# A gated delta-rule layer on eight cores: block inverses of 16x16 solved in a batch, gate rows moved by DMA, three merges in place of six levels

## The edit

The inverses of the 16x16 diagonal blocks are no longer built by levels. The diagonal blocks of four chunks (4 chunks, 4 heads and 8 blocks along the diagonal, so 128 blocks of 16x16) are written to DRAM by 8 DMAs (one for each group of 16 partitions, in pieces of 16 elements) and loaded with one whole block of 256 elements in each of the 128 partitions, solved by 15 steps of a multiply and a reduction on VectorE, stored, and read back by 8 DMAs for each pair of chunks. Three merges (16 to 32, 32 to 64, 64 to 128) follow on TensorE, in seven steps for each pair. The first batch (chunks 0 to 3) is solved before the pairs start, the second (chunks 4 to 7) in pieces between the steps of the first pair. The rows of the gates, before spread by ScalarE copies and TensorE, go through DRAM and come back broadcast over the partitions by DMA; the decay of four chunks is then one activation of 128x2048. The products of keys for all chunks stand between the last projections. The z projection moves ahead of the "kv" ones, four of the ScalarE count passes move into the first pair, and the selection into the third; some semaphores are merged. Removed level code is in the listing above and left out here.

```diff
+        STEPS = 7
         RECUR = [[(0, "ks")], [(0, "vn")], [(0, "ds")], [(1, "ks")], [(1, "vn")], [(1, "ds")], []]
-        PREPARE = [[(-1, "b")], [(0, "a")], [(0, "u"), (1, "s")], [(0, "b")], [(1, "a")], [(1, "u"), (2, "s")], []]
-        PREPARE_FIRST = [[], [(-2, "b")], [(-1, "b"), (0, "a")], [(0, "u"), (1, "s")], [(0, "b")], [(1, "a"), (1, "u")],
-                         [(2, "s")]]
+        PREPARE = [[], [0], [], [], [1], [], []]
+        FIRST = [[0], [1], [], [2], [3], [], []]
         PAIRS = NT // 2
 
 
-        def delta_pairs(pre, level_x, rec):
+        def delta_pairs(pre, step_x, rec):
 
             for p in range(PAIRS):
-                for l in range(LEVELS):
-                    level_x(p, l)
-                    for x, piece in RECUR[l] if p else ():
+                for i in range(STEPS):
+                    step_x(p, i)
+                    for x, piece in RECUR[i] if p else ():
                         rec(2 * p - 2 + x, piece)
...
+                    for c in FIRST[i] if p == 0 else [2 * p + 2 + x for x in PREPARE[i]]:
+                        if c < NT:
+                            pre(c, "b")
...
+                dve.transpose(row_T[:, 0, :], gate(G_CUM)).then_inc(gate_v, 1)
...
+            dve.transpose(row_T[:, 1, :], gate(G_BRK)).then_inc(gate_v, 1)
...
+        B_OUT = 64
+
+        def kk_bank(c):
+            return bank((4, 5, 7, 6)[c % 4])
+
         def pre_dve(dve, step, c, piece):
             if piece == "u":
-                dve.wait_ge(d_exp, c + 1)
-                dve.wait_ge(d_pre, 3 * c + 3)
+                dve.wait_ge(d_exp, c // BATCH + 1)
+                dve.wait_ge(d_kk, c + 1)
+                if c % 2 == 0:
+                    landed = 16 * (c // 4 + 1)
+                    dve.wait_ge(g_moved if c // 2 % 2 else b_moved, (G_MOVED if c // 2 % 2 else B_OUT) + landed)
+                if c == OWN:
+                    dve.wait_ge(own_kept, 1)
                 for h in range(H4):
-                    ins = dve.scalar_tensor_tensor(out=upper[c % 4][:, hcol(h)], in0=bank(7)[:, hcol(h)],
-                                                   scalar=gate(G_RK, c)[:, h:h + 1], in1=decayT[c][:, hcol(h)],
+                    ins = dve.scalar_tensor_tensor(out=upper[:, c, hcol(h)], in0=kk_bank(c)[:, hcol(h)],
+                                                   scalar=gate(G_RK, c)[:, h:h + 1], in1=upper[:, c, hcol(h)],
                                                    op0=ALU.mult, op1=ALU.mult)
                 step(ins)
-                dve.tensor_tensor(upper[c % 4], upper[c % 4], bank(5), ALU.mult).then_inc(d_upper, 1)
+                dve.tensor_tensor(upper[:, c, :], upper[:, c, :], beta_rows[c // 2 % 2][:, c % 2, :], ALU.mult
+                                  ).then_inc(d_upper, 1)
...
+        SOLVE_AT = {(0, 0): (1, 3), (0, 2): (3, 6), (0, 4): (6, 9), (0, 5): (9, 13), (1, 0): (13, BASE)}
+
+        def low_dve(dve, step, k, q0=1, q1=BASE):
+
+            if q0 == 1:
+                dve.wait_ge(low_moved, LOW_MOVED * (k + 1))
+                dve.wait_ge(inv_zero, 3 * k + 1)
+            for q in range(q0, q1):
+                step(dve.scalar_tensor_tensor(out=low_part[:, 0:q, 0:q], in0=low_inv[:, 0:q, 0:q], scalar=-1.0,
+                                              in1=low[:, 0:q, q].unsqueeze(1).broadcast_to([P, q, q]), op0=ALU.mult,
+                                              op1=ALU.mult))
+                ins = dve.tensor_reduce(low_inv[:, 0:q, q], low_part[:, 0:q, 0:q], AX.X, ALU.add)
+                if q < BASE - 1:
+                    step(ins)
+                else:
+                    ins.then_inc(low_done, 1)
 
         def delta_dve(dve, step):
             def pre(c, piece):
                 pre_dve(dve, step, c, piece)
 
...
+            def turned(p):
+
+                dve.wait_ge(inv_back[p % 2], INV_BACK * (p // 2 + 1))
+                if p == 1:
+                    dve.wait_ge(raw_done, QU + 1)
                 for x in range(2):
                     c = 2 * p + x
...
+                    dve.transpose(inv[c % 4], invT[c]).then_inc(d_invx, 1)
+
+            def step_x(p, i):
+                if p == 2 and 1 <= i <= SELECT_PARTS:
+                    selected_dve(dve, step, i - 1)
+                if (p, i) == (0, 0):
+                    turned(0)
+                if (p, i) in SOLVE_AT:
+                    low_dve(dve, step, 1, *SOLVE_AT[p, i])
+                if i == 4 and p + 1 < PAIRS:
+                    turned(p + 1)
+                for x in range(2):
+                    c = 2 * p + x
+                    if i == 1:
+                        dve.wait_ge(d_dx, n_merge(p, 0, x))
+                        for at in range(0, P, 2 * BASE):
+                            ins = dve.tensor_scalar(blocks(invT[c], at, BASE, at + BASE),
+                                                    blocks(bank(2 * x + 1), at, BASE, at + BASE), -1.0, None, ALU.mult)
+                        ins.then_inc(d_invt, 1)
+                        dve.wait_ge(d_invt, n_two(p, 0, x))
+                        dve.transpose(inv[c % 4], invT[c]).then_inc(d_invx, 1)
+                    elif i == 3:
+                        dve.wait_ge(d_dx, n_merge(p, 1, x))
+                        for at in range(0, P, 4 * BASE):
+                            ins = dve.tensor_scalar(blocks(invT[c], at, 2 * BASE, at + 2 * BASE),
+                                                    blocks(bank(2 * x + 1), at, 2 * BASE, at + 2 * BASE), -1.0, None,
+                                                    ALU.mult)
+                        ins.then_inc(d_invt, 1)
+                    elif i == 6:
+                        dve.wait_ge(d_dx, n_merge(p, 2, x))
+                        dve.tensor_scalar(blocks(invT[c], 0, HALF_P, HALF_P), top(bank(2 * x))[0:HALF_P, :, :], -1.0,
+                                          None, ALU.mult).then_inc(d_inv, 1)
 
...
         def pre_act(act, c, piece):
-            if piece == "s":
+            if piece == "a":
+
+                cs = slice(BATCH * c, BATCH * (c + 1))
                 if c == 0:
...
+                    act.wait_ge(g_moved, G_MOVED)
+                    act.wait_ge(gate_s, 9)
+                for t in range(BATCH * c, BATCH * (c + 1)):
+                    for h in range(H4):
+                        ins = act.activation(upper[:, t, hcol(h)], upper[:, t, hcol(h)], ACT.Relu, scale=-1.0,
+                                             bias=gate(G_CUM, t)[:, h:h + 1])
                 ins.then_inc(d_dif, 1)
                 act.wait_ge(d_dif, c + 1)
-                act.activation(decayT[c], growb[c], ACT.Exp, scale=-1.0).then_inc(d_exp, 1)
+                act.activation(upper[:, cs, :], upper[:, cs, :], ACT.Exp, scale=-1.0).then_inc(d_exp, 1)
             elif piece == "b" and c < OWN:
                 act.wait_ge(d_pre2, 2 * c + 1)
                 if c >= 4:
@@ -1107,14 +1144,22 @@
             def pre(c, piece):
                 pre_act(act, c, piece)
 
-            def level_x(p, l):
+            def step_x(p, i):
+                if p == 0 and i < CUTS_LATE:
+                    cut_act(act, CUTS - CUTS_LATE + i)
                 for x in range(2):
...
+                    if i in (0, 2):
+                        act.wait_ge(d_n1, n_merge(p, i // 2, x))
+                        act.activation(n1[x], bank(2 * x), ACT.Copy).then_inc(d_n1s, 1)
+                    elif i == 4:
+
+                        act.wait_ge(d_tr, 2 * p + x + 1)
+                        act.activation(top(inv[(2 * p + x) % 4])[0:HALF_P, :, :], top(bank(2 * x))[0:HALF_P, :, :], ACT.Copy
+                                       ).then_inc(d_top, 1)
+                    elif i == 5:
+                        act.wait_ge(d_n1, n_merge(p, 2, x))
+                        act.activation(top(n1[x])[HALF_P:P, :, :], top(bank(2 * x + 1))[HALF_P:P, :, :], ACT.Copy
+                                       ).then_inc(d_n1s, 1)
 
...
+        def low_pool(pool, step, k):
+
+            if k == 0:
+                pool.wait_ge(row_sum, UNITS)
+            else:
+                pool.wait_ge(inv_out, 16)
+            step(pool.memset(low_inv, 0.0))
+            pool.affine_select(out=low_inv, in_=low_inv, compare_op=ALU.not_equal, fill=1.0, base=0,
+                               pattern=[[1, BASE], [-1, BASE]], channel_multiplier=0).then_inc(inv_zero, 1)
+
+        def delta_pool(pool, step):
+            low_pool(pool, step, 0)
+            pool.wait_ge(key_ready, 2)
+            pool.memset(inv_pairs[0], 0.0).then_inc(inv_zero, 1)
+            pool.wait_ge(l2_done, 1)
+            pool.wait_ge(d_exp, NBATCH)
+            pool.tensor_copy(attnT, upper[:, OWN, :]).then_inc(own_kept, 1)
+            pool.wait_ge(proj_mm, NJOBS)
+            pool.memset(inv_late, 0.0).then_inc(inv_zero, 1)
+            low_pool(pool, step, 1)
+
+        G_OUT, G_MOVED = 64, 80
+
+        def gate_rows_sp(sp):
+
+            def rows_out(r, moved):
+
+                for k in range(4):
```

(176 more changed lines are left out.)

234 lines of the change are left out of this document (53 added, 181 removed).

## The computation

```python
kb = k * beta[..., None]
Lmat = jnp.where(strict, jnp.einsum('bhnid,bhnjd->bhnij', kb, k) * decay, 0.0)
T = lax.linalg.triangular_solve(eye + Lmat, broadcast(eye), left_side=True, lower=True, unit_diagonal=True)
u = T @ (v * beta[..., None])
w = T @ (kb * jnp.exp(G)[..., None])
...
def step(state, xs):                       # over the chunks, in order
    v_new = u_c - w_c @ state
    o = q_dec @ state + a_c @ v_new
    state = state * g_last + k_dec.T @ v_new
```

## The kernel as it stood

| what | value |
|---|---|
| time, median of 3 runs | 917.45 us (902.53 to 960.96) |
| the profiled execution's own time | 904.73 us |
| its span on the slowest core | 903.0 us |
| PE, DVE, ACT, POOL busy | 80%, 56%, 36%, 28% of the span |
| 220 to 240 us | PE busy 16.18 of 20, ACT 19.45, DVE 10.46, clock 1.00 |
| 238 to 402 us | PE busy 156.41 of 164, DVE 92.48, ACT 61.20, POOL 76.97, clock 0.86 |
| 240 to 260, 260 to 280, 280 to 300 us | clock 0.51, 0.76, 0.97 |
| last projection matmul ends | 236.2 us |
| first attention matmul on the chain | 401.4 us |
| first experts' rows on the chain | 505.4 us |

### One profiled run, no edit

How to read it: one execution, slowest core, us unless ns; L and a number is a source line. 1 busy time by engine, 2 the same in 40 slices (tenths; PEclk the granted TensorE clock), 3 DMA queues, 4 the chain that set the end, 5 groups by cost and what they waited for, 6 DMA issues and landing times.

```text
span 903.0 us, 9232 instructions; the slowest of 8 cores (895.9 to 903.0 us)
## 1 busy us (share of the span) xinstructions
PE 723.7 (80%) x3114; PEld 458.9 (51%) x3114; DVE 502.9 (56%) x1122; ACT 328.7 (36%) x740; POOL 256.1 (28%) x278
## 2 busy tenths in 40 slices
PE   2689999999899999999999677485866557486677
PEld 1585645454598999887759433132322222132222
DVE  1554788774457556644327474746547473744434
ACT  4324788588634443134331312120312112121111
POOL 5002011110535465410003234152433424153320
PEclk9699999999868999699999789898897969799888
DMA  8986645830500000003186999999999999999995
GB/s 257 332 253 218 210 140 187 241 132 1 186 1 24 1 1 2 1 1 94 47 201 199 332 333 333 331 334 337 335 335 326 333 335 336 334 338 334 331 327 195
DMA packets 41056, 193.80 MB, mean 215 GB/s; under 512 B 5105, under 2 KB 5361, under 8 KB 23601
## 3 DMA queue, kind: packets, MB, share of 16 engines
q0 software_dynamic: 23408, 151.27, 50.4%
q1 hardware_dynamic: 17602, 41.94, 15.3%
HBM read 192.67 MB, written 0.52 MB: 214 GB/s over the span
## 4 chain that ended last, share of the span: by engine, by line
PE 52%; DMA 26%; DVE 11%; ACT 6%; issue 3%; POOL 1%; SPq 0%; POOLq 0%; DVEq 0%; ACTq 0%
DMA arena<-uv_tab,idx 21%; PE pair L1969 12%; PE pair L1729 10%; PE pair L1249 5%; PE pair L1228 5%; PE pair L1683 3%; DMA arena<-uv_tab,half_idx 3%; PE pair L549 3%; DMA arena<-x 2%; PE pair L1551 2%; PE pair L1504 1%; PE pair L1469 1%; ACT own_rows L822 1%; PE pair L1280 1%; PE pair L758 1%
## 5 line engine op out<-in xcount | busy, mean ns | idle before, releaser
L1729 PE MATMUL pair<-arena,diag 128*128 128x512 f32 x512 | 264.8, 674 | 127.0 <-ACT diag L1759 126.7
L1729 PEld LDWEIGHTS pair<-arena,diag 128*128 128x128 f32 x512 | 107.0, 216 | 284.2 <-ACT diag L1759 164.8
L1838 DVE CUSTOM_DVE_ANT_0 arena<-arena 128x1024 f32<-128x1024 f32 x128 | 155.8, 1223 | 163.2 <-DMA arena<-uv_tab,idx 162.9
L1653 POOL DMA_INDIRECT arena<-uv_tab,idx x126 | 135.5, 1075 | 341.0 <-PE pair L1729 226.3
L1969 PE MATMUL pair<-arena 128*128 128x512 f32 (+1 forms) x368 | 140.0, 539 | 0.0
L1759 ACT ACTIVATE diag<-ident,act 128x128 f32<-128x128 f32 x128 | 45.4, 395 | 202.2 <-DVE act L1825 194.4
L1166 POOL TENSOR_TENSOR arena<-arena,level 128x512 f32<-128x512 f32 x56 | 71.1, 1293 | 110.3 <-PE pair L1228 56.0
L1969 PEld LDWEIGHTS pair<-arena 128*128 128x128 f32 x368 | 64.2, 190 | 68.7 <-issue 68.7
L1228 PE MATMUL pair<-arena 128*128 128x64 f32 x384 | 53.6, 296 | 7.9 <-POOL arena L1166 4.1
L1228 PEld LDWEIGHTS pair<-arena 128*128 128x128 f32 x384 | 52.1, 215 | 9.6 <-issue 5.0
L1249 PE MATMUL pair<-arena 128*128 128x64 f32 x384 | 55.1, 304 | 0.0
(11 more groups left out here) (299 smaller groups left out, 895.0 us busy)
## 6 DMA issues: line engine op xcount, KB each, us to landing
arena<-w_rows POOLq DMA_DIRECT2D x32, 512.0 KB, 5.1
arena<-w_in SPq DMA_DIRECT2D x6, 2048.0 KB, 12.0
arena<-w_mod SPq DMA_DIRECT2D x8, 1024.0 KB, 32.0
arena<-w_query SPq DMA_DIRECT2D x4, 2048.0 KB, 11.2
arena<-x SPq DMA_DIRECT2D x2, 2048.0 KB, 13.4
arena<-w_out SPq DMA_DIRECT2D x2, 2048.0 KB, 8.4
arena<-uv_tab,idx POOLq DMA_INDIRECT x126, 26.1
own_rows<-w_first SPq DMA_DIRECT2D x1, 1840.0 KB, 27.1
```

Source lines behind the costliest of these rows:

```text
L1653: pool.indirect_dma_start(out=ring[j % RING], out_offset=None, in_=uv_tab[:, :], in_offset=row).then_inc(row_in[j % RING], 16)
L1729: ins = pe.matmul(bank(hf), diag[j % 4][:, :], uv[:, D + hf * HALF:D + (hf + 1) * HALF], start=(j == 0), stop=(j == NJ - 1))
L1838: dve.tensor_tensor_reduce(out=junk[j % 2], in0=uv[:, 0:D], in1=h2, scale=1.0, scalar=0.0, op0=ALU.mult, op1=ALU.add, accum_out=dots[:, j: ...
```

## Measured

New time over old: 0.9679, so faster.

| what | before | after |
|---|---|---|
| median time | 909.99 us (900.39 to 960.96, 4 runs) | 872.98 us (871.58 to 881.89, 4 runs) |
| ratio after to before | | 0.9679, 95% interval 0.9641 to 0.9717 |
| span of the profiled core | 903.0 us | 869.9 us |
| TensorE busy, from 238 us to the first attention matmul, profiled core | 156.41 of 164 us | 96.34 of 136 us |
| first attention matmul, eight cores | 398.1 to 403.7 us | 361.1 to 373.5 us |

The kernel is 3.2% faster, by some 29 us. The first attention matmul comes 33 us earlier on the median of the eight cores (400.9 and 367.7 us).

The account below looks back on a forecast made before the run. It took TensorE's level matmuls between projections and attention as the bound: stage end at 260 + 34 + 3 x 24 = 366 us against 401, 35 us less; from a median of 917 it predicted 884 us, range 860 to 908.

Parts of the forecast that it names:

- its own sum said 35: End of the stage between projections and attention: 366 us against 401, so 35 us less.
- The first term, 109 + 10 us of matmuls to 47: TensorE's level matmuls and transposes into invT, 109 + 10 us, become three merges of about 47 us at full clock.
- Gate rows, "about 10 us go too": TensorE's matmuls and transposes that spread the gate rows, about 10 us, also go.
- The start near 260: First solve's round trip through DRAM, from upper at about 222 us, ends near 260; level matmuls began at 240 before.
- The fear of 15 us for a scatter, the strongest way to a slower kernel: Scatters of 15 us, twice per solve, serial on one queue, hold the first pair until 290: 920 us; slower 0.09.
- The pairs, 34 + 3 x 24 = 106 us: Four pairs of chunks after the start: first 34 us, delayed by the second solve, the others 24 each, from about 36.
- TensorE bounds the stage: Between last projections and attention TensorE is busy 156.4 of 164 us, the chain of waits running through its level matmuls.

## Review

### Why the prediction was right, and where its steps were not

**The cause.** The time fell by some 29 us (ratio 0.968) because TensorE has far less to do between the projections and the attention. Of 118.6 us in the matmuls that build the inverses 56 are left, and the masks that GpSimd made for every level are gone. On the profiled core TensorE's busy time from 238 us to the attention fell from 156 to 96 us (7 of them the last projection), while its idle time rose from 7.6 to 39.7 us: 28 us less, nearly the whole difference. Fewer matmuls alone do not do it. The old kernel with three of its six levels left out was 11 us faster; with GpSimd's masks left out too it was 27 us faster (ratio 0.970). So half the levels and the masks' chain going together are worth about the whole gain. The masks alone, with all six levels, were not left out, and the rest of the kernel was packed closer in both experiments; what the masks or the packing do by themselves is not shown.

Two solves are paid out of the gain: without the first the changed kernel is 13 us faster still, without the second 7. These two overlap. In the changed kernel VectorE waits 8.3 to 9.1 us in the first pair for the blocks of the second solve, and only 1.3 to 1.7 us once the first solve is gone; TensorE's wait of 3 to 5 us behind it is in both sizes. Counted once, the start (9 us) and the first pair (6.5 us) give an estimate of 857 us for a changed kernel with neither solve, 43 less than before and 16 less than the old kernel with half the levels and no masks. What makes these last 16 was not taken apart: upper made ahead for all chunks, wider products with fewer transposes, the gate rows, and 48 records of key products (7.2 us) that now stand before the stage, while the projections end no later (238.0 us, before 239.0, medians of the cores). Only the gate rows' matmuls were tried: leaving them out for six of eight chunks gave 3 us.

**Total: right, with some luck.** 884 us was forecast, in a range of 860 to 908, and 873 was measured. The forecast took 33 us off a median of 917 (its own sum said 35); the base that goes with 873 by the ratio is 902, and the gain was 29. The end of the stage was forecast at 366 us; it lies at 361 to 373 on the eight cores. Terms that were off either way made up this sum, as follows.

**The first term, 109 + 10 us of matmuls to 47: about right, and mis-sized in what it buys.** The new products and their small transposes are busy for 56 us. But the step from "half the records" to "half the time" assumed full clock and nearly no pauses. Halving the levels of the old kernel took out 42 us of work at full clock and gave 11 us. In its trace TensorE waits 2.4 to 2.9 us at the start of each pair but the first for three GpSimd operations in a row, and works at half clock behind each wait (16 records in 3.64 us against 1.90). Removing the masks was no term of the sum; it is worth 16 us once the levels are halved.

**Gate rows, "about 10 us go too": too high.** Without these matmuls in six of eight chunks the old kernel gained 3 us, where 72 records at 0.11 us are 8.

**The start near 260: right on the slowest core, and not by its terms.** The forecast let the round trip begin at 222 us and end near 260. On seven cores the blocks were ready at 222 to 226 and TensorE's first product came at 254 to 258; on the slowest core, whose projections ended at 244.6 us, both came later, at 230.4 and 262.4. From the ready blocks to the first product it is 32 us on every core, not 38. The terms named in the forecast, two scatters of 5 to 8 us, a load and a store (3.4 us each, if the load it quotes is taken for both) and 8 to 10 us of solve, add to 25 to 33 us, so some 5 to 13 of its 38 had no term. Measured, a scatter is eight DMAs issued 0.43 to 0.47 us apart that land in 1.7 to 1.9 us, some 5 us in all; load and store took 2.0 and 1.7 and the solve 9.1. In place of the missing term stands a wait of 7 us: the loaded blocks wait for VectorE, which first does a convolution, itself 6.8 us late because of ScalarE, and the upper of two more chunks. The fear of 15 us for a scatter, the strongest way to a slower kernel, was too high by a factor of three. The Trainium skill, page "DMA: Bandwidth & Descriptors", section "Anatomy of one DMA — SWDGE (gpsimd) path", gives a fixed cost of about 2.0 us for a DMA on GpSimd's path; the 1.7 to 1.9 us here, on SyncE's queue and in pieces of 64 bytes, agree with it in size.

**The pairs, 34 + 3 x 24 = 106 us: 111 measured, shared out otherwise.** The first took 25.1 (25.1 to 26.5 on the eight cores). The second solve costs it 6.5 us in the median, by the kernel without it, and not ten, and without it the pair takes 19.3 and not 24. The others took 26.0, 32.9 and 27.0. The selection for the attention, which the change moves into the third pair, was overlooked; that pair is the longest of the four on every core, and a wait of 4.1 us for VectorE ends it. That the selection is its cause was not tried.

**The bound.** "TensorE bounds the stage" was right for the old kernel, but its rate is not fixed. With 20 us of needless transposes the old kernel was only 5 to 6 us slower, because the granted clock rose from 0.51 to 0.74 in 240 to 260 us, from 0.76 to 1.00 in the 20 us behind, and from 0.75 to 0.98 in 360 to 380. The Trainium skill, page "TensorE: Matmul & The Clock Gate", section "What's actually happening", says that the array gets 1.2 GHz when it has been idle and 2.4 GHz when it has been busy; the 3.6 to 3.75 us of sixteen records behind a pause against 1.90 to 1.95 in a busy stretch agree. Why the old kernel's 240 to 260 us had 0.51 with TensorE 95% busy by the trace (0.51 to 0.74 on the eight cores) is not settled; a pause of 4.0 us stands ahead of it.

### What to carry to other kernels

In a stage of short float32 matmuls, price work taken from TensorE at less than its busy time: of 42 us of matmuls left out 31 did not show in the time, and the trace has about that much in new pauses and lost clock, until what the pauses waited for (a chain of 1.3 us GpSimd operations) was taken away too. Sending small blocks to DRAM and back to use another layout takes 30 us here with the solve in it, of which some 14 are the moves and 7 a wait for the engine that uses the data; look at what stands ahead of it on that engine (another order was not tried here), and start while TensorE still has other work. Leave out one such trip at a time and add the gains with care: the two here share a wait, since the second trip goes out only behind the first. Look for moved small work (a selection, a count) in the stage that has just become short.

### What the runs showed of the hardware

- 180 more transposes, 20 us at full clock, cost 5 to 6 us in one kernel, since the granted clock rose with them (clock not granted in 240 to 400 us: 18.0 us in the median of the cores without them, 5.2 with them); in the changed kernel they cost 8.5 us on the median core and 15 on the slowest.
- DMAs of 16 KB in 64-byte pieces from SBUF to DRAM land in 1.7 us (median of 16), no later than those of 128 KB in rows of 1 KB (1.7 us, two of them); the queue issues one in 0.43 to 0.47 us.
- A GpSimd multiply of 128x512 takes 1.29 us, while VectorE's of the same size, with one operand in PSUM, takes 0.69.
- In one execution of the changed kernel with the added transposes core 0 was granted 0.78 and 0.81 in 200 to 240 us with TensorE busy throughout, while cores 2 and 7 had 1.00 there.
